# Attention steps of a two-layer hybrid decoder: the order of transposes, fill matmuls, values' matmuls and q copies

### What does this kernel compute?

```python
def swa_sink_attention(h, w_qkv, b_qkv, sinks, w_o):
    qkv = h @ w_qkv + b_qkv
    q, k, v = ...                                  # in blocks of 128 queries
    kb, vb = band(k), band(v)                      # 256 keys: the block before and this one
    scores = jnp.einsum('bnqkgd,bnskd->bnkgqs', q, kb).astype(jnp.float32) * (HEAD_DIM ** -0.5)
    scores = jnp.where(mask[None, :, None, None], scores + bias, -jnp.inf)
    m = jnp.maximum(jnp.max(scores, axis=-1, keepdims=True), sink)
    p = jnp.exp(scores - m)
    denom = jnp.sum(p, axis=-1, keepdims=True) + jnp.exp(sink - m)
    probs = (p / denom).astype(v.dtype)
    o = jnp.einsum('bnkgqs,bnskd->bnqkgd', probs, vb).reshape(B, S, N_HEADS * HEAD_DIM)
    return o @ w_o
```

### What was edited?

On TensorE a step's order was scores, values' matmuls, three fill matmuls, transposes, the rest of the step's fill. It becomes scores, three fill matmuls, transposes, two fill matmuls, values' matmuls, the rest of the fill. Step 2, which has no values' matmuls, gets nine fill matmuls ahead of its transposes where it had three. Step 18, the last, keeps its values' matmuls first. On ScalarE the q copy of a step goes ahead of the copy of the transposed unit. No instruction is added or taken out, the amount of fill in each step stays, and no buffer changes.

```diff
                     at = FILL_TO[st - 1] if st > 0 else 8
                     if st < 16:
                         scores(t, st)
-                    if st >= 3:
+                    if 2 <= st < 18:
+
+                        n = 9 if st == 2 else 3
+                        fill(f, at, at + n)
+                        at += n
+                        turns(t, st - 2)
+                    if 3 <= st:
+                        if st < 18:
+                            fill(f, at, at + 2)
+                            at += 2
                         pv(t, st - 3)
-                    if 2 <= st < 18:
-                        fill(f, at, at + 3)
-                        at += 3
-                        turns(t, st - 2)
                     if st >= 17 and f + 2 < NF:
...
                 for st in range(18):
-                    if st >= 2:
-                        turned_out(t, st - 2)
                     if st == 1:
                         q_out(t, 3)
                     elif 3 <= st < 7:
                         q_out(t, st + 1)
+                    if st >= 2:
+                        turned_out(t, st - 2)
                     if st < 16:
                         exps(t, st)
```

### What did one profiled run look like?

How to read it: one execution, slowest core, us unless ns; L and a number is a source line. 1 busy time by engine, 2 the same in 40 slices (tenths; PEclk the granted TensorE clock), 3 DMA queues, 4 the chain that set the end, 5 groups by cost and what they waited for, 6 DMA issues and landing times.

```text
span 2607.1 us, 44558 instructions; the slowest of 8 cores (2596.2 to 2607.1 us)
## 1 busy us (share of the span) xinstructions
PE 2407.0 (92%) x12328; PEld 1084.2 (42%) x12328; DVE 1763.1 (68%) x2658; ACT 1553.4 (60%) x3481; POOL 1088.4 (42%) x1226
## 2 busy tenths in 40 slices
PE   2778999999999999999899899899999999999997
PEld 0333444444444444444444444444444444444443
DVE  5564758676777767758748748758668667577573
ACT  3434555555556555756756856856766766667562
POOL 2342627273645543413416415525434344344251
PEclk9899999999999999999999999999999999999999
DMA  9999958686776857345235235245244344342342
GB/s 225 151 217 240 212 179 203 191 210 199 193 215 176 224 164 258 105 143 209 86 122 219 91 129 196 100 141 185 99 146 179 105 157 163 112 178 103 131 168 99
DMA packets 63600, 431.65 MB, mean 166 GB/s; under 512 B 7168, under 2 KB 7168, under 8 KB 25472
## 3 DMA queue, kind: packets, MB, share of 16 engines
q1 hardware_dynamic: 51120, 327.57, 38.2%
q0 software_dynamic: 6192, 40.41, 11.5%
q10 hardware_dynamic: 6048, 60.82, 6.3%
HBM read 418.31 MB, written 73.40 MB: 189 GB/s over the span
## 4 chain that ended last, share of the span: by engine, by line
PE 66%; ACT 11%; DMA 10%; DVE 7%; issue 4%; POOL 1%; DVEq 0%; ACTq 0%; SPq 0%; POOLq 0%
PE ps L327 40%; PE ps L368 14%; ACT win L723 8%; DMA wslot<-wbf 5%; DVE nmax L944 4%; PE ps L565 4%; DMA wslot<-wall 4%; PE ps L310 3%; PE ps L423 2%; DMA wbf<-wslot 1%; PE ps L529 1%; PE ps L386 1%; ACT ta L681 1%; POOL win L1177 1%; PE ps L495 1%
## 5 line engine op out<-in xcount | busy, mean ns | idle before, releaser
L327 PE MATMUL ps<-hn,wslot 128*128 128x512 bf16 x5632 | 1241.2, 382 | 53.9 <-DMA wslot<-wall 19.9
L893 DVE SCALAR_TENSOR_TENSOR ta<-ps,par_s,ta 128x511 f32<-128x511 f32 (+1 forms) x1408 | 962.1, 742 | 279.3 <-ACT ulast L686 239.2
L327 PEld LDWEIGHTS ps<-hn,wslot 128*128 128x128 bf16 x5632 | 553.0, 98 | 736.0 <-issue 87.5
L681 ACT ACTIVATE ta<-ps,par_s 128x512 f32<-128x512 f32 x704 | 543.3, 777 | 469.1 <-PE ps L327 468.5
L368 PE MATMUL ps<-actb,wslot 128*128 128x512 bf16 x2816 | 673.6, 380 | 26.7 <-ACT qT L728 10.8
L1085 POOL TENSOR_TENSOR actb<-ta 128x512 bf16<-128x512 f32 x352 | 451.6, 1283 | 421.5 <-ACT ta L665 416.5
L368 PEld LDWEIGHTS ps<-actb,wslot 128*128 128x128 bf16 x2816 | 262.9, 98 | 339.4 <-issue 60.5
L1075 POOL TENSOR_TENSOR ta<-ta,corr 128x4 f32<-128x4 f32 x308 | 100.6, 327 | 683.9 <-DVE ta L893 682.7
L1177 POOL TENSOR_TENSOR win<-win,rden 128x1024 bf16<-128x1024 f32 (+1 forms) x128 | 238.9, 1866 | 291.4 <-DVE rden L952 289.0
L633 ACT ACTIVATE sq<-h 128x512 bf16<-128x512 f32 x320 | 189.4, 623 | 223.7 <-PE ps L310 116.2
L723 ACT ACTIVATE win<-win,nmax 128x257 f32<-128x257 f32 (+1 forms) x512 | 252.5, 496 | 59.9 <-DVE nmax L944 59.8
(11 more groups left out here) (76 smaller groups left out, 1483.7 us busy)
## 6 DMA issues: line engine op xcount, KB each, us to landing
wslot<-wbf SPq DMA_DIRECT2D x205, 1024.0 KB, 5.8
wslot<-wbf SPq DMA_DIRECT2D x120, 704.0 KB, 4.8
wbf<-wall POOLq DMA_DIRECT2D x21, 1024.0 KB, 19.6
hmid<-h ACTq DMA_DIRECT2D x8, 2048.0 KB, 8.6
h<-hmid ACTq DMA_DIRECT2D x16, 1024.0 KB, 8.4
out<-h ACTq DMA_DIRECT2D x8, 2048.0 KB, 11.7
wslot<-wall POOLq DMA_DIRECT2D x11, 1024.0 KB, 28.0
wbf<-wslot SPq DMA_DIRECT2D x11, 1024.0 KB, 16.3
```

The costliest lines, as they stand in the source:

```text
L327: mm = pe.matmul(ps[ch % 6][:, :], wslot[s][:, kc * 512 + sub * 128: kc * 512 + sub * 128 + 128], hn[:, kc, :], start=(kc == 0), stop=(kc ...
L681: act.activation(out=TA[k % 4][:, ag, :], in_=ps[ch % 6][:, :], func=AF.Identity, bias=pc(cb_col(l, jj, ag)), scale=pc(cw_col(l, 2, jj, ag ...
L893: dve.scalar_tensor_tensor(out=TA[k % 4][:, ag, sh:512], in0=ps[ch % 6][:, 0:512 - sh], scalar=pc(cw_col(l, tap, jj, ag)), in1=TA[k % 4][: ...
```

### How long did it take before?

| | |
|---|---|
| time, median of 3 runs | 2600.78 us (lowest 2600.65) |
| the profiled execution's own time | 2608.15 us |
| span of its slowest core (of 8) | 2607.1 us (cores 2596.2 to 2607.1) |
| granted TensorE clock, mean of each core | 0.982 to 0.987 of full speed |
| TensorE matmul busy | 2407.0 us, 92% |
| VectorE busy | 1763.1 us, 68% |
| ScalarE busy | 1553.4 us, 60% |
| GpSimd busy | 1088.4 us, 42% |
| chain that ended last, by engine | PE 66%, ACT 11%, DMA 10%, DVE 7%, issue 4% |

### What was predicted before the run?

The prediction took ordinary attention steps to be bound by the loop of maxima, exponentials and reciprocal, not by TensorE. 2600.8 us less 11 for steps 5 and 6, plus 1 to 2 for the tail, gave 2591 us, range 2583 to 2601.

### What happened to the run time?

The kernel needs nearly the same time, 0.42% less.

| | before | after |
|---|---|---|
| time, median | 2600.7 us | 2591.4 us |
| time, ratio of after to before | 1 | 0.9958, 95% interval 0.9948 to 0.9969 |
| by that ratio, in us of the 2601 us before | | 10.9 less (8 to 13.5) |
| length of the second of the 8 attention windows | 108.08 us | 106.88 us |
| all 8 attention windows, one core | 860.0 us | 850.7 us |

The kernel became 0.4% faster; the medians differ by 9.3 us, which lies in the interval. The length of an attention window is read off the timeline as the time from the end of one tile's input projection to the start of the next. The length of a step is the time from the first exponential of the step before to its own.

A forecast was written before the change was run, and what follows sets the result against it.

The forecast's parts named there:

- The ordinary steps keep their 3.7 us: Attention steps: the loop of maxima, exponentials and reciprocal sets the period and is untouched, so ordinary steps stay at 3.7 us.
- 1.2 to 1.45 us back per window from steps 5 and 6: Steps 5 and 6, 1.48 us over two ordinary steps: untying the TensorE-ScalarE knot returns 10 to 12 us over 8 windows.
- two stalls of TensorE: TensorE's fill waiting for the q copy, 0.97 then 1.35 us: first goes, second shrinks to some 0.3 us.
- transposes that come 0.4 us sooner: TensorE in the knot: transposes put ahead of the values' matmuls come about 0.4 us earlier.
- About 0.2 us a window lost at the end: Window's end: values' matmuls behind last transposes, which wait for GpSimd, cost perhaps 0.2 us a window, 1 to 2 us total.
- The strongest way to the other side: 13 ordinary steps: GpSimd wait delays fill and scores, 0.3 us each, about 2621 us; chance of over 2% slower 0.02.
- The forecast sum: Whole kernel: 2600.8 us less 11 for steps 5 and 6, plus 1 to 2 for the tail, gives 2591 us.

### Why was the prediction right?

**The main cause.** The gain comes from the q copies of four steps (3 to 6), moved ahead of the copy of the transposed unit on ScalarE. Before, a q copy stood behind a copy of 1.01 us, which itself waited for TensorE's transposes. TensorE's fill needs the PSUM bank that the q copy empties, and the next scores and transposes stand behind that fill. In the third of the eight windows, read on core 7, the wait went once around: TensorE idle 0.97 us, then 1.35 us, ScalarE idle 1.33 us, and steps 5 and 6 of the window took 4.06 and 4.88 us, where an ordinary step takes 3.74 us. With the q copy moved alone, both steps take 3.74 us, and the kernel takes 0.9952 of the time before (0.9938 to 0.9966). With TensorE's new order alone they take 3.94 and 4.55 us, and the ratio is 0.9993 (0.9982 to 1.0004). The whole change has 0.9958 (0.9948 to 0.9969), 10.9 us of 2601 us. That the q copy was waiting for nothing but its place in the queue is in the timeline of before, from the same window:

```profile
1454.30 1.24 PE L423 MATMUL ps<-mx,wslot 128*128 128x512 bf16 x5
...
1459.12 1.01 ACT L736 COPY win<-ps 128x1024 bf16<-128x1024 bf16 x1 [0.49 <-PE ps L495]
...
1460.03 0.69 ACT L728 ACTIVATE qT<-ps,par_s 128x512 bf16<-128x512 f32 x1
...
1462.59 1.29 DVE L936 SCALAR_TENSOR_TENSOR win<-ps,tab 128x512 f32<-128x512 f32 x2 [2.20 <-PE ps L474]
```

The five fill matmuls that complete the q projection behind the second wait began at 1454.30 us and took 1.24 us, the exponentials ahead of its copy ended at about 1458.6 us, and the copy of the result began at 1460.03 us, after ScalarE had stood idle 0.49 us for transposes and copied the transposed unit. The new order takes away these last 1.4 us: the q copy then begins right behind the exponentials (at 1439.99 us, where the last of them ends). The late fill reached step 6 in two ways that ended together, over the transposes and the copies on ScalarE (the exponentials began at 1465.49 us) and over the scores, for which the bias on VectorE stood idle 2.20 us (the maxima behind it ended at 1465.28 us).

The Trainium skill, page "TensorE: Matmul & The Clock Gate" (the table at its head), says that ScalarE, VectorE and GpSimd take their instructions strictly first in, first out. The trace agrees: a q copy whose data had been ready since about 1455.5 us, 4.5 us, did not pass the copy ahead of it, not even while ScalarE stood idle.

**"The ordinary steps keep their 3.7 us"** was right in seven of the eight windows: they take 3.73 or 3.74 us before and after, although TensorE's order in them is another one (but for one step of 4.0 us in the fifth window, which is there before too, and one of 3.85 us in the fourth, which is not, and for steps in which the granted clock fell). The reason given, a loop of maxima, exponentials and reciprocal, holds too: in the third window of after, exponentials begin at 1441.74 us, the reciprocal behind them at 1443.99 us, the next maxima at 1444.16 us and the next exponentials at 1445.48 us, and with the maxima taken over half of the keys (the reduction falls from 1.22 to 0.69 us) the step falls to 3.48 us, and then TensorE is busy without a gap. TensorE's work in a step is thus 3.48 us, and its slack 0.26 us.

**"1.2 to 1.45 us back per window from steps 5 and 6."** It was 1.47 us a window, just above the upper end: 8.95 us for the two steps became 7.48 us. Of the two stalls of TensorE the first was to go and the second to shrink to some 0.3 us; the first went and the second is 0.19 us. The prediction put this down to two things, the q copies and transposes that come 0.4 us sooner. The second of them is not needed. Alone it takes 0.46 us off the two steps; on top of the moved q copies it takes nothing off, since with those alone the two steps are already ordinary.

**"About 0.2 us a window lost at the end."** Right in size: from the exponentials of step 15 to the output projection 10.40 us became 10.64 us in six windows, 8.98 us became 9.35 us in the last, and in the third window nothing changed (10.69 us in both; why is open), 1.8 us in all. The reason holds as well: with step 17 alone put back to the old order, the same stretch is 10.40 us again. The transposes wait for GpSimd in either order, and what stands behind them is done later.

**The strongest way to the other side** (the wait for GpSimd pushes scores back in every ordinary step) came true in small, in the first window. Some of its units have 128 keys, not 256, so the loop is shorter there and late scores show. Ahead of step 9 the transposes waited 0.32 us for GpSimd, and the next scores began 0.33 us after the exponentials of step 8, where before the change they began 0.08 us ahead of them. Before, the steps 8 to 10 took 3.20, 3.37 and 3.78 us, after it 3.20, 3.78 and 3.74 us, and so again four steps later, 0.76 us in that window. With the q copies moved alone these steps are as before. In the other windows nearly all steps keep their 3.74 us: there the loop hides it.

**The sum.** Seven windows at 1.47 us and the first at 1.85 us are 12.1 us; less 1.8 us at their ends and 0.8 us in the first, that is 9.5 us. The windows of one core fell from 860.0 to 850.7 us, 9.3 us, and the measured 10.9 us holds that within its interval of 8 to 13.5 us. The forecast sum, 11 us less 1 to 2 us, came this near partly by luck: it had some 1 us too little for the two steps, and no term for the 0.8 us lost in the first window, and the two nearly cancel. The new order on TensorE cost 2 to 3 us of what the q copies gave by the trace: the second window takes 106.88 us with the whole change and 106.64 us with the q copies alone, the first 101.24 and 100.24 us. All 8 windows, as means of the cores traced, took 860.4 us before, 850.3 us with the whole change, 848.3 us with the q copies alone, 859.3 us with TensorE's order alone, and 848.5 us with the whole change but step 17 put back. The timed ratios of the whole change and of the q copies alone, 0.9958 and 0.9952, have intervals too wide to tell them apart.

**Waits are not time.** TensorE's waits for q copies fell by 18 us, its waits for `hn` by 24 us, and the kernel gained 11 us. The latter were slack: with the q copies moved alone they are still there, 29.6 us, and the windows are as short (848.3 us).

### What carries over to other kernels?

Where two engines take turns, look for a copy that has its data and stands in its queue behind one that is still waiting; if the other engine needs its result (here an emptied PSUM bank), moving it ahead can end the wait on both sides. Here that cost nothing and took the kernel to 0.9952 of its time. Reordering the engine that does not set the ordinary step's length gained nothing that could be told from nothing (0.9993), and work moved behind an instruction that waits for a third engine came later at the end of the pipeline, where no slack is left (0.24 us a window). Before counting on slack, find what sets the step: shorten the suspected loop and see at which length the next engine takes over (here 3.74 to 3.48 us).

### What did the runs show of the hardware that had not been expected?

The granted clock fell in some windows, in the kernel before and in all the others but the one with maxima over half of the keys, after TensorE had waited early in the window: 1.9 to 2.2 us for GpSimd in step 2 before, 1.7 us for `vv` (the values, taken out of PSUM by VectorE) in step 3 after. The table by stretches shows such a window of after:

```profile
1421.00:1425.00 4.00, 4.00 (x32) 2.38 (x31) 3.51 (x7) 2.65 (x9) 0.40 (x1) 1.00 0.00 0
1425.00:1429.00 4.00, 2.85 (x21) 1.06 (x19) 2.85 (x5) 2.97 (x9) 2.29 (x3) 1.00 0.71 227
1429.00:1433.00 4.00, 2.85 (x17) 1.15 (x18) 3.51 (x7) 3.55 (x10) 2.29 (x3) 0.74 0.33 135
1433.00:1437.00 4.00, 4.00 (x27) 1.57 (x26) 1.77 (x5) 3.36 (x10) 1.29 (x3) 0.84 0.02 4
```

The clock is 1.00 at first, then 0.74 and 0.84 as means over 4 us, that is part of the time at full speed, 2.4 GHz, and part at half, 1.2 GHz. Five fill matmuls took 2.12 us there and take 1.25 us in other steps; step 4 of this window took 4.83 us.

The clock fell in 20 of 56 windows before (all cores) and in 6 of 28 after (cores 4 to 7), the first window of each core left out, and cost 0.8 to 1.1 us each time. The same wait of 1.72 us stands in another window of after with no fall. The Trainium skill, page "TensorE: Matmul & The Clock Gate" (section "What's actually happening"), says that a clock gate sets TensorE's rate by how busy it was of late; the trace agrees as far as the fall comes behind idle time.

Whether the change made the falls rarer is not shown by 20 of 56 and 6 of 28 alone, but the other runs point that way: with TensorE's old order and the q copies moved it fell in 25 of 56 windows, with TensorE's new order in 10 of 56 (q copies in the old place) and 11 of 56 (step 17 put back), that is 45 of 112 with the old order and 27 of 140 with the new. The new order splits the one wait of 1.9 us or more in two, 0.6 to 1.0 us in step 2 and 1.3 to 1.7 us in step 3. With maxima over half of the keys no wait there is longer than 0.7 us, and the clock fell in none of 56 windows. The cores of one execution are not independent of each other, so how much of the gain this is stays open.
